# One more expert block of the second and third group scattered to memory instead of summed on chip by matmuls

### Which function is being tuned?

```python
def moe(h, w_router, b_router, w_gate_e, w_up_e, w_down_e, w_gate_s, w_up_s, w_down_s):
    ...
    gates = jnp.einsum('nk,nke->ne', wk, jax.nn.one_hot(idx, N_EXPERTS, dtype=jnp.float32)).astype(t.dtype)
    act = jax.nn.silu(jnp.einsum('nd,edf->nef', t, w_gate_e)) * jnp.einsum('nd,edf->nef', t, w_up_e) * gates[:, :, None]
    routed = jnp.einsum('nef,efd->nd', act, w_down_e)
    shared = (jax.nn.silu(t @ w_gate_s) * (t @ w_up_s)) @ w_down_s
    return (routed + shared).reshape(B, T, D)

def reference(...):
    ...
        x_lat = x_lat + m[:, 2][:, None, :] * o
        h = modulate(rmsnorm(x_lat, norm2_g[l]), m, 3)
        x_lat = x_lat + m[:, 5][:, None, :] * moe(h, *moe_w)
    ...
    y_sample = rmsnorm(x_lat, final_g)
```

### What does the change do?

Block 4 of the second and of the third group is no longer placed, but scattered like blocks 1, 3, 6, 8 and 9. `SCATTERED`, the counts of the waits and the branches for placed and scattered blocks follow from the tuple.

```diff
 FIXED = 4
-PLACED = (0, 2, 4, 5, 7)
+PLACED = (0, 2, 5, 7)
 SCATTERED = BPG - len(PLACED)
 FIRST_PLACED = (BPG - 3, BPG - 2)
 ENDING = (0, 2, BPG - 3, BPG - 2, BPG - 1)
```

### What does the profiler show before the change?

The page is one execution under the profiler, slowest core; times in us unless marked ns, Lnnn a source line. Parts: engine busy times, 40 slices in busy tenths (PEclk is TensorE's granted clock), DMA queues, the critical chain, the costliest instruction groups (busy, mean ns, idle before and its releaser), DMA issues.

```text
span 933.5 us, 12173 instructions
## 1 busy us (share of the span) xinstructions
PE 878.9 (94%) x4185; PEld 514.0 (55%) x4185; DVE 436.4 (47%) x961; ACT 254.6 (27%) x416; POOL 138.7 (15%) x224
## 2 busy tenths in 40 slices
PE   4799999899999989999999999999999999999991
PEld 2387876799998864544344444444444444444440
DVE  1662492577665564243344423632443442443386
ACT  2537633443433240123121121121112112212111
POOL 7400000000002041121110111011111012012202
PEclk9799999999999999999999999999999999999996
DMA  9974876422245397899999999999999999999971
GB/s 353 346 261 172 306 289 226 108 80 85 91 135 213 138 399 285 304 338 396 373 403 420 404 400 405 422 390 408 408 407 410 420 399 407 410 407 401 403 322 67
DMA packets 82416, 294.24 MB, mean 315 GB/s; under 512 B 16876, under 2 KB 33320, under 8 KB 57408
## 3 DMA queue, kind: packets, MB, share of 16 engines
q1 hardware_dynamic: 62352, 263.21, 70.7%
q0 software_dynamic: 11312, 25.85, 9.3%
q10 hardware_dynamic: 8704, 4.54, 1.9%
HBM read 286.11 MB, written 20.71 MB: 329 GB/s over the span
## 4 chain that ended last, share of the span: by engine, by line
PE 76%; DMA 10%; DVE 6%; issue 3%; ACT 2%; ACTq 1%; SPq 0%; POOL 0%; DVEq 0%; POOLq 0%
PE bank L1530 26%; PE bank L1549 13%; PE bank L1144 7%; PE bank L1146 6%; PE bank L1145 6%; DMA y_dram<-y_sb,slot_row 4%; PE bank L1518 4%; DMA chunk_raw<-in_w_ada_dram 3%; PE bank L1426 2%; DMA b_t<-in_b_ada_dram 2%; PE bank L1224 1%; PE bank L1172 1%; DMA dn<-in_w_down_e_dram 1%; PE bank L1443 1%; PE bank L1658 1%
## 5 line engine op out<-in xcount | busy, mean ns | idle before, releaser
L1530 PE MATMUL bank<-gu,x_t 128*64 128x512 f32 (+1 forms) x1024 | 283.8, 596 | 2.7 <-DVE ffn_acc L2238 1.7
L1530 PEld LDWEIGHTS bank<-gu,x_t 128*64 128x64 f32 (+1 forms) x1024 | 101.3, 150 | 160.7 <-issue 157.5
L1549 PE MATMUL bank<-dn,a_t 128*64 128x512 f32 (+1 forms) x512 | 145.4, 597 | 0.5 <-DMA dn<-in_w_down_e_dram 0.5
L2104 DVE TENSOR_TENSOR act_sb<-silu_sb,bank 128x256 f32<-128x256 f32 x40 | 16.8, 421 | 194.8 <-ACT silu_sb L1105 194.8
L1105 ACT ACTIVATE silu_sb<-bank 128x256 f32<-128x256 f32 x40 | 15.4, 385 | 316.2 <-PE bank L1530 316.2
L1549 PEld LDWEIGHTS bank<-dn,a_t 128*64 128x64 f32 (+1 forms) x512 | 48.5, 150 | 69.7 <-issue 68.8
L1144 PE MATMUL bank<-h_hi,chunk_lo 128*128 128x384 f32 x240 | 84.0, 350 | 0.0
L1146 PE MATMUL bank<-h_hi,chunk_hi 128*128 128x384 f32 x240 | 80.5, 335 | 0.0
L1145 PE MATMUL bank<-h_lo,chunk_hi 128*128 128x384 f32 x240 | 80.4, 335 | 0.0
L792 POOL DMA_INDIRECT y_dram<-y_sb,slot_row x23 | 38.5, 1675 | 259.7 <-DVE slot_row L1987 225.7
L780 POOL DMA_INDIRECT xg<-h_dram,slot_tok x40 | 41.5, 1038 | 198.5 <-DVE slot_row L1987 175.8
(11 more groups left out here) (365 smaller groups left out, 1102.6 us busy)
## 6 DMA issues: line engine op xcount, KB each, us to landing
gu<-in_w_gate_e_dram SPq DMA_DIRECT2D x64, 1024.0 KB, 16.9
gu<-in_w_up_e_dram SPq DMA_DIRECT2D x64, 1024.0 KB, 19.8
dn<-in_w_down_e_dram SPq DMA_DIRECT2D x64, 1024.0 KB, 17.2
chunk_raw<-in_w_ada_dram SPq DMA_DIRECT2D x24, 1024.0 KB, 8.7
chunk_raw<-in_w_in_dram SPq DMA_DIRECT2D x18, 1024.0 KB, 5.3
chunk_raw<-in_w_out_dram SPq DMA_DIRECT2D x4, 1024.0 KB, 4.9
y_dram<-zeros POOLq DMA_DIRECT2D x1, 3072.0 KB, 17.9
chunk_raw<-in_w_pa_dram SPq DMA_DIRECT2D x2, 1024.0 KB, 4.9
```

Of the source, the lines that this page charges most:

```text
L1530: mm = pe.matmul(bank[2 + u % 2][at_x, :].rearrange("p (g n) -> p g n", g=2), x_t[:, cols], wide[:, :, k, :], start=(k == 0), stop=(k == K ...
L1549: mm = pe.matmul(outs[half][at_x, :], a_t[:, cols], dn[slot_of(x, first)][:, wc], start=(k == 0), stop=(k == 1))
```

### How fast was the old version?

| what | value |
|---|---|
| time, median of 3 (range) | 935.74 us (935.3 to 937.28) |
| the profiled execution's own time | 935.27 us |
| its span | 933.5 us |
| TensorE (PE) busy | 878.9 us, 94% |
| VectorE (DVE) busy | 436.4 us, 47% |
| GpSimd (POOL) busy | 138.7 us, 15% |
| the rolled loop (second and third group) | about 506 to 780 us of the span |

### What happened to the run time?

Change in run time: +0.37%.

| | before | after |
|---|---|---|
| time, median of 9 runs each (range) | 936.77 us (935.3 to 939.36) | 939.08 us (937.04 to 947.61) |
| ratio, 95% interval | | 1.0037 (1.0019 to 1.0055) |
| profiled execution: own time, span | 935.27, 933.5 us | 937.71, 935.9 us |
| PE, DVE busy | 878.9, 436.4 us | 873.2, 425.7 us |
| scatters that add to `y_dram` | 23 | 25 |

What follows compares the result with a forecast made beforehand. TensorE was taken to set the loop's pace, busy 123.19 of 125 us: 935.7 us, minus 5.5 for two placements, plus 1.5 given back on the memory side, gives 931.7 us, range 929.3 to 937.0.

Steps and rivals of the forecast that it cites:

- TensorE's saving: Turn 5 of two groups: twelve placing matmuls go from each, 2.7 us per placement, 5.5 us for two.
- such waits: Block 5 now waits for block 4's scatter, as block 4 did for block 3's; number unchanged, nothing added.
- The memory side: Loop's DMA engines, share 1.01 at 405 GB/s: faster turns and two added scatters give back 1.5 us.
- the weight queue's waits for TensorE: In the loop the weight-loading queue waits for TensorE to release buffers, 132.4 and 92.0 us; taken as TensorE setting the pace.
- The scatters' own cost: Two added scatters: within the 1.5 us given back; on the slower side about 1 to 1.5 us each.
- the other side: Loop: DMA truly saturated, shorter turns only become waits for weights, scatters add transfer time; about 938.5 us; slower 0.18.

### Why was the prediction wrong?

**Main cause.** The 16 DMA engines had almost no time left in the loop before the change. The kernel lost 2.3 us (936.77 to 939.08) because the time that TensorE saved turned into waits for weights, and because the two added scatters took another 3.2 us of the full engines. With a small cut of the loads, half of the down weights of four experts left out in each of the second to fourth group (about 2.1 MB per group), the same change made the kernel 8.8 us faster (934.75 to 925.95 us) with no wait for weights left.

**TensorE's saving: right, a little too small.** The prediction had 2.7 us for each of the two placements, 5.5 us in all. It compared a light turn that places nothing with turns that place, by their starts in the chain of waits, where the heavy turn 8 begins 0.14 us late (615.38). Block 4 is placed in a heavy turn (turn 5), and TensorE's own times give 3.1 us there: before the change a heavy turn that places takes 15.08 us (615.24 to 630.32) and one that places nothing 11.99 (642.00 to 653.99). Gate/up products of the kernel before, and then of the kernel after (columns: start us, us, engine, line and operation):

```profile
505.82 7.13 PE L1530 MATMUL bank<-gu,x_t 128*128 128x512 f32 x16
...
615.24 7.11 PE L1530 MATMUL bank<-gu,x_t 128*128 128x512 f32 x16
...
642.00 7.11 PE L1530 MATMUL bank<-gu,x_t 128*128 128x512 f32 x16
653.99 7.09 PE L1530 MATMUL bank<-gu,x_t 128*64 128x512 f32 x32
...
776.58 7.11 PE L1530 MATMUL bank<-gu,x_t 128*128 128x512 f32 x16
...
893.12 7.09 PE L1530 MATMUL bank<-gu,x_t 128*64 128x512 f32 x32
```

```profile
505.62 7.13 PE L1530 MATMUL bank<-gu,x_t 128*128 128x512 f32 x16
...
638.51 7.11 PE L1530 MATMUL bank<-gu,x_t 128*128 128x512 f32 x16
...
774.00 7.11 PE L1530 MATMUL bank<-gu,x_t 128*128 128x512 f32 x16
...
896.13 7.09 PE L1530 MATMUL bank<-gu,x_t 128*64 128x512 f32 x32
```

In the second group, where no wait for weights had begun yet, turn 5 went from 15.28 us (572.98 to 588.26) to 11.99 us (572.77 to 584.76), 3.3 us less: the placement, and 0.2 us for which the placed block had waited for the scatter of the block before it. The prediction held such waits for equal in number and added nothing; that was nearly so, since the next turn, whose placed block now follows a scatter, took 14.93 us (584.76 to 599.69), as it had before. With the small cut of the loads, the time from the first gate/up product of the second group to the last of the kernel fell from 386.47 to 379.69 us, so the unhindered saving is about 6.8 us, of which some 6.2 us are the two placements.

**The memory side: the step that failed.** The prediction let faster turns and added scatters give back an estimated 1.5 of the 5.5 us. They gave back everything and more:

| between first gate/up products | before | after | change |
|---|---|---|---|
| second group (505.82 to 642.00; 505.62 to 638.51) | 136.18 us | 132.89 us | -3.3 us |
| third group (to 776.58; to 774.00) | 134.58 us | 135.49 us | +0.9 us |
| last group (to its last gate/up product, 893.12; 896.13) | 116.54 us | 122.13 us | +5.6 us |

In the second group the saving is kept. In the third, 3.1 us saved meet 4.0 us of new waits for weights. Most is lost in the last group, of which the change touches nothing: 3.9 us of waits and 1.7 us of a slowed clock, below. In all TensorE waits 8.3 us for up weights. This looks like loads that had a lead, which was used up first: two plain copies in memory, added to the second and third group of the kernel before, also made TensorE wait in the last group alone (119.36 us against 116.54).

A sign stood in the profile of before: a DMA share of 1.01 at 405 GB/s over 125 us, with every 10 us from 505 to 885 at 0.98 or more. The mean alone doesn't decide: with the small cut and five blocks placed it was still 1.00 (395 GB/s, 505 to 640 us), and there the saving was kept, but single stretches of 10 us fell to 0.79. The cut freed an estimated 5 us of DMA time in each of three groups (2.1 MB at 422 GB/s), 15 us in all, more than the 6.8 us of shorter turns and the 3.2 us of scatters that the change asks for. The Trainium skill, "HBM Reference", section "Specifications (TRN2)", says that a core streaming alone reaches about 425 GB/s, bounded by its 16 DMA engines; the trace agrees, with 420 to 424 GB/s in stretches of about 10 us without scatters and gathers.

**What misled: the weight queue's waits for TensorE.** The prediction read 132.4 us of waits of the SyncE queue for TensorE's releases as a sign that memory had time. A queue that waits to issue doesn't mean idle engines: what it had issued before was still being moved. In the second and third group of the kernel before, a load of 1.05 MB, 2.5 us of work at 422 GB/s, took a median of 18.7 us (gate), 21.9 (up) and 22.8 (down) from issue to landing, most of it behind other loads; after the change it took 21.2, 24.4 and 25.7 us. In the kernel after, the queue itself is held back more often. Some of its issues, columns start us, us, engine, line and operation:

```profile
659.18 1.46 SPq L545 DMA_DIRECT2D gu<-in_w_gate_e_dram  x1
660.73 2.08 SPq L545 DMA_DIRECT2D gu<-in_w_up_e_dram  x1
663.07 1.92 SPq L545 DMA_DIRECT2D gu<-in_w_gate_e_dram  x1
665.08 2.06 SPq L545 DMA_DIRECT2D gu<-in_w_up_e_dram  x1
667.32 2.59 SPq L556 DMA_DIRECT2D dn<-in_w_down_e_dram  x1
686.30 0.33 SPq L545 DMA_DIRECT2D gu<-in_w_gate_e_dram  x1
```

The last of them, which came 17 us after the one before it, took 0.33 us; five in a row took 1.5 to 2.6 us. From 505 to 885 us 29 issues took over 1 us, against 6 in the kernel before. By itself that doesn't show a loss: with the small cut and four placed, where no weights are late, it was 14.

**The scatters' own cost: lost in the 1.5 us.** The prediction counted the two scatters into that estimate, but priced them only for the other side, at 1 to 1.5 us each, which is 2 to 3 us and more than the whole estimate. They took 1.6 us of DMA time each, and with the data of these two scatters left out the kernel ran in 935.64 us, 3.4 us less than with it. Two plain copies of 0.79 MB each, put into the kernel before with nothing else changed, cost 3.4 us (940.01 us): in this loop DMA time becomes kernel time. The prediction's other side (saturated DMA, shorter turns that only become waits, and the scatters on top, 938.5 us) was the right account, and 0.18 was too small a chance for it. That its time came so close is partly luck: of the 3.2 us by which the three groups together grew, 1.7 us are the slowed clock, which it didn't have.

**A part of the loss is the clock.** After the longest wait for weights TensorE's clock fell. The timeline of the kernel after, and then its windows (last three columns: granted clock, DMA share, GB/s):

```profile
853.61 7.09 PE L1530 MATMUL bank<-gu,x_t 128*64 128x512 f32 x32 [0.78 <-DMA gu<-in_w_up_e_dram]
867.70 8.79 PE L1530 MATMUL bank<-gu,x_t 128*64 128x512 f32 x32 [2.25 <-DMA gu<-in_w_up_e_dram]
```

```profile
865.00:867.60 2.60, 0.45 (x6) 0.34 (x4) 2.11 (x7) 0.69 (x1) 0.54 (x1) 1.00 1.00 419
867.70:871.00 3.30, 3.30 (x9) 1.10 (x11) 1.17 (x1) 0.00 (x0) 2.43 (x2) 0.52 1.01 425
```

TensorE had been idle for most of 2.6 us; then the granted clock was 0.52, mostly the lower level of 1.2 GHz, and the gate/up product took 8.79 us instead of 7.09: 1.7 us lost once. The Trainium skill, "TensorE: Matmul & The Clock Gate", section "HAM oscillation — how this bites in real kernels", tells of waits for DMA that lower the clock of the matmuls behind them, and here the trace agrees. How often this happened in the executions without a profile isn't shown.

**What stays open.** The pair with the small cut differs by 8.8 us in the medians and by 7.0 us in the spans of the two profiled executions, of which the one with five placed took 933.24 us, 1.5 us under its median; the rest is not explained. And what sets how late a scatter lands isn't shown: with half of all down weights left out and five blocks placed, the kernel got slower, 941.0 us, with scatters that held up placed blocks (6.0 us of TensorE's time, 1.0 us before). That effect was seen, not measured by itself.

### What carries over to other kernels?

When TensorE is busy and nothing waits for weights, check all the same whether the DMA engines have time left, because a change that buys TensorE's time with DMA work can lose both. A mean DMA share of 1 doesn't tell it: it was 1.01 in the kernel before, which in the end kept no saving, and 1.00 with the small cut of the loads, which kept 6.8 us. Look at the rate and at the emptiest short stretch too (here 405 GB/s and 0.98, against 395 GB/s and 0.79). Price such a change in DMA time as well (here 1.6 us per scatter against 3.1 us of TensorE per placement), and don't read the waits of the issuing queue as idle engines. Look for the loss behind the change too: here most of it fell into the last group, which the change didn't touch. A cut of a few MB of the loads, in the kernel before and in the changed one, shows which of the two engines decides.

### What did the runs show of the hardware that was not expected?

A scatter that adds rows in memory moved 0.33 MB in 1.6 us of the 16 engines' time, about 206 GB/s, half of the 422 GB/s of plain loads.

A wait of 2.25 us for weights was followed by the lower clock in two profiles (the kernel after, and the one with the emptied scatter, where the product behind the wait took 8.78 us); after waits of 1.46 us in the kernel after and 1.88 us in the one with the added copies, the product took its usual 7.09 us. The length of the wait alone doesn't decide it: with half of all down weights left out and five placed, TensorE waited 1.81 us ahead of nine placing matmuls, the granted clock was then 0.68 to 0.70, and the next gate/up product took 7.94 us, while after a wait of 2.02 us in the same execution it took 7.09.

Fewer bytes were not faster by themselves: without half of all down weights, the kernel with five placed blocks took 941.0 us against 936.6. In its profile TensorE's placing matmuls waited 6.0 us from 505 us on, against 1.0 us before; one scatter that they waited for landed 11.7 us after its issue instead of 9.96.
